# Two residual blocks on one core: the context's keys and values projected behind the MLP instead of ahead of it

### Which function is being tuned?

```python
# first block, its end
x = x + mixed @ w_out                                # S = 512 tokens, D = 1024
x = x + square(relu(rmsnorm(x, g_mlp) @ w_ff1)) @ w_ff2    # D_FF = 4096
# second block, its start
hc = ada_norm(ctx, norm1_g, shift_ctx, scale_ctx)    # M = 256 context tokens
k_ctx, v_ctx = hc @ w_in[:, 1536:1792], hc @ w_in[:, 1792:2048]
h = ada_norm(x, norm1_g, shift, scale)               # needs the MLP's output
proj = h @ w_in                                      # 14 tiles of 128 columns first
...                                                  # k_ctx, v_ctx are read in its attention
```

### Which lines change?

The context's four chunks move in the weight stream from behind `w_out` to behind `w_ff2`. The context's keys are projected around the sums of the second block's norm, its values around that norm's spread. The MLP's group begins behind the last chunk of `w_out`; its norm's sums and spread are issued inside the group, ahead of steps 8 and 17 of its 32. The group of `proj` goes through three k tiles with its first three chunks, where it went through two. Buffers are placed elsewhere, and the load of `window` waits for the last chunk of the values.

```diff
-    def group_unit(q, names, hi, lo, ready, cols=S, first=GROUP_FIRST):
+    GROUP_OF_THREE = [(k, i) for k in range(3) for i in range(3)] + [(k, 3) for k in range(3)]
+    def group_unit(q, names, hi, lo, ready, cols=S, first=GROUP_FIRST, beside={}):
...
-        for k, i in order:
+        for n, (k, i) in enumerate(order):
+            if n in beside:
+                beside[n](q)
...
-    chi, clo = place("ctxhi", 144, [P, KT, M], F32R), place("ctxlo", 152, [P, KT, M], F32R)
+    chi, clo = place("ctxhi", 182, [P, KT, M], F32R), place("ctxlo", 190, [P, KT, M], F32R)
...
@@ out_pe
-        for b in range(2):
-            q.wait_ge(*norm_ctx.tile(KT - 1))
-            tile_unit(q, ("ctxk", b), b, chi, clo, cols=M)
-        norm_mlp.total(q)
-        for n in range(2):
-            rows_unit(q, ("ctxv", n), 2, MT, chi, clo, 4 * n, MIX)
-            if n == 0:
-                norm_mlp.spread(q)
+    def ctx_keys_pe(q, b):
+        q.wait_ge(*norm_ctx.tile(KT - 1))
+        tile_unit(q, ("ctxk", b), b, chi, clo, cols=M)
+
+    def ctx_values_pe(q, n):
+        rows_unit(q, ("ctxv", n), 6, MT, chi, clo, 4 * n, MIX)
...
@@ out_act
-        for b in range(2):
-            split_high(q)
-            ... (copy of kctx)
+        split_high(q)
         norm_mlp.root(q)
-        split_high(q, 3)
         ... (copy of mlp_r)
-        ... (copy of vctx)
@@ mlp_pe
-                group_unit(q, up[:4], hhi, hlo, norm_mlp.tile)
+                group_unit(q, up[:4], hhi, hlo, norm_mlp.tile, beside={8: norm_mlp.total, 17: norm_mlp.spread})
...
+        ctx_keys_pe(q, 0)
         norm_tokens.total(q)
+        ctx_keys_pe(q, 1)
@@ proj_pe
+        ctx_values_pe(q, 0)
         norm_tokens.spread(q)
+        ctx_values_pe(q, 1)
         next(filters)
...
-                group_unit(q, [("proj", n) for n in range(4)], hhi, hlo, norm_tokens.tile)
+                group_unit(q, [("proj", n) for n in range(4)], hhi, hlo, norm_tokens.tile, first=GROUP_OF_THREE)
@@ proj_act
+        split_high(q)
+        ctx_keys_act(q, 0)
         norm_tokens.root(q)
         split_high(q)
+        ctx_keys_act(q, 1)
+        split_high(q, 2)
         for k in range(KT):
             q.wait_ge(*mix_dve.at("gains"))
             norm_tokens.high(q, k, hhi, mod[:, SH1 + k, 0:1])
+            if k == 0:
+                split_high(q)
+        ctx_values_act(q)
@@ sync_program
-        fetch(q, "window", window[:], t["window"])
...
         load_through(q, "proj", 4)
+        q.wait_ge(*used.at("ctxv", 1))
+        fetch(q, "window", window[:], t["window"])
@@ stream_plan
-    for b in range(2):
-        tile(("ctxk", b), "w_in_2", k_at + b * P)
-    rows(("ctxv",), "w_in_2", k_at + MIX, MIX)
     ... (w_ff1, w_ff2)
+    for b in range(2):
+        tile(("ctxk", b), "w_in_2", k_at + b * P)
+    rows(("ctxv",), "w_in_2", k_at + MIX, MIX)
```

More of the change, by code:

```diff
@@ L1160, in program @@
     ctx = place("ctx", 136, [P, KT, M])
-    chi, clo = place("ctxhi", 144, [P, KT, M], F32R), place("ctxlo", 152, [P, KT, M], F32R)
+    chi, clo = place("ctxhi", 182, [P, KT, M], F32R), place("ctxlo", 190, [P, KT, M], F32R)
     kctx, vctx = place("kctx", 198.25, [P, 2, M]), place("vctx", 200.25, [P, MT, MIX])
-    norm_ctx, norm_mlp = Norm("ctx", ctx, M, 191, sums=6, spread=6, preload=False), Norm("mlp", resid, S, 172)
+    norm_ctx, norm_mlp = Norm("ctx", ctx, M, 198.25, sums=6, spread=6, preload=False), Norm("mlp", resid, S, 172)
     mlp_r = place("mlp_r", 178, [P, S])
@@ L1179, in out_pe, with ctx_keys_act, ctx_values_act @@
                 tile_unit(q, ("w_out", i), slot_bank("w_out", i), mixhi, mixlo)
-        for b in range(2):
-            q.wait_ge(*norm_ctx.tile(KT - 1))
-            tile_unit(q, ("ctxk", b), b, chi, clo, cols=M)
-        norm_mlp.total(q)
-        for n in range(2):
-            rows_unit(q, ("ctxv", n), 2, MT, chi, clo, 4 * n, MIX)
-            if n == 0:
-                norm_mlp.spread(q)
+    def ctx_keys_pe(q, b):
[3 more added lines that the diff above has]
+        rows_unit(q, ("ctxv", n), 6, MT, chi, clo, 4 * n, MIX)
+    def ctx_keys_act(q, b):
+        q.wait_ge(*used.at("ctxk", b))
+        q.e.activation(kctx[:, b, :], bank[b][:, 0:M], ACT.Copy).then_inc(*ctx_act.up("k", b))
+        take(ctx_act, "ctxk", b)
+    def ctx_values_act(q):
+        q.wait_ge(*used.at("ctxv", 1))
+        for tt in range(MT):
+            q.e.activation(vctx[:, tt, :], bank[6 + tt][:, 0:MIX], ACT.Copy).then_inc(*ctx_act.up("v", tt))
+            take(ctx_act, "ctxv", "rows", tt)
     def mix_high(q, k):
@@ L1226, in out_act @@
             norm_mlp.square(q, i)
-        for b in range(2):
-            split_high(q)
-            q.wait_ge(*used.at("ctxk", b))
-            q.e.activation(kctx[:, b, :], bank[b][:, 0:M], ACT.Copy).then_inc(*ctx_act.up("k", b))
-            take(ctx_act, "ctxk", b)
+        split_high(q)
         norm_mlp.root(q)
-        split_high(q, 3)
         q.wait_ge(*norm_pe.at("mlp", "spread"))
@@ L1236, in out_act @@
         take(norm_act, "mlp", "r")
[L1237 to L1240, removed]
     def out_dve_program(q):
@@ L1270, in program @@
     ft = [place(f"ff_t{i}", 172 + 2 * i, [P, S]) for i in range(2)]
-    norm_tokens = Norm("tokens", resid, S, 182, bufs=3, sums=3, spread=4)
+    norm_tokens = Norm("tokens", resid, S, 168, bufs=3, sums=3, spread=4)
     def down_unit(q, name, n, nk, b0, hi, lo):
@@ L1447, in filters_dve @@
         q.wait_ge(*fl_pe.at("layer", 1))
+        q.wait_ge(*norm_tokens.tile(KT - 1))
         sine_dve(q, "sine 1", bank[5][0:64, :], cols[0:64, COL_AT["filt_b1"]:COL_AT["filt_b1"] + 1])
```

### Where does the old version spend its time?

The page is one execution under the profiler, slowest core; times in us unless marked ns, Lnnn a source line. Parts: engine busy times, 40 slices in busy tenths (PEclk is TensorE's granted clock), DMA queues, the critical chain, the costliest instruction groups (busy, mean ns, idle before and its releaser), DMA issues.

```text
span 2214.7 us, 23929 instructions
## 1 busy us (share of the span) xinstructions
PE 2133.3 (96%) x10030; PEld 1724.3 (78%) x10030; DVE 765.9 (35%) x1117; ACT 850.4 (38%) x1273; POOL 845.1 (38%) x351
## 2 busy tenths in 40 slices
PE   6999999999989999999999999997999998999998
PEld 5887777887767877888888886775888886888886
DVE  3002111861522233633012116778422235533202
ACT  4235553644633434434224223345423223333221
POOL 3432224542132723435444442432344442544441
PEclk9999999999999999999999999998999999999998
DMA  4322323231243523333333322231233331333331
GB/s 157 106 76 77 114 78 128 91 99 63 105 152 143 171 95 137 120 96 105 105 95 95 95 77 99 87 113 64 77 97 100 98 95 48 114 95 97 103 96 47
DMA packets 60545, 222.16 MB, mean 100 GB/s; under 512 B 6836, under 2 KB 7348, under 8 KB 60054
## 3 DMA queue, kind: packets, MB, share of 16 engines
q1 hardware_dynamic: 60438, 220.64, 30.5%
HBM read 218.51 MB, written 2.10 MB: 100 GB/s over the span
## 4 chain that ended last, share of the span: by engine, by line
PE 90%; DVE 6%; ACT 2%; issue 1%; DMA 1%; POOL 0%; DVEq 0%; ACTq 0%
PE bank L246 17%; PE bank L247 17%; PE bank L248 17%; PE bank L1285 4%; PE bank L1286 4%; PE bank L1287 4%; PE bank L267 2%; PE bank L285 2%; PE bank L287 2%; PE bank L286 2%; PE bank L268 2%; PE bank L269 2%; PE bank L543 2%; PE bank L333 1%; PE bank L418 1%; PE bank L771 1%
## 5 line engine op out<-in xcount | busy, mean ns | idle before, releaser
L226 POOL TENSOR_TENSOR wlo<-raw,whi 128x1024 fp32r<-128x1024 f32 x347 | 844.9, 2439 | 1334.2 <-ACT whi L221 1333.9
L246 PE MATMUL bank<-hhi,whi 128*128 128x512 f32 x1432 | 564.8, 394 | 5.7 <-DVE gu L2262 2.0
L248 PE MATMUL bank<-hhi,wlo 128*128 128x512 f32 x1432 | 558.1, 390 | 0.0
L247 PE MATMUL bank<-hlo,whi 128*128 128x512 f32 x1432 | 558.0, 390 | 0.0
L221 ACT ACTIVATE whi<-raw 128x1024 fp32r<-128x1024 f32 x347 | 364.7, 1053 | 438.4 <-PE bank L1287 198.5
L246 PEld LDWEIGHTS bank<-hhi,whi 128*128 128x128 f32 x1432 | 269.2, 188 | 67.2 <-issue 8.2
L247 PEld LDWEIGHTS bank<-hlo,whi 128*128 128x128 f32 x1432 | 269.3, 188 | 57.1 <-issue 1.9
L248 PEld LDWEIGHTS bank<-hhi,wlo 128*128 128x128 f32 x1432 | 269.2, 188 | 56.3
L1285 PE MATMUL bank<-ff_uhi,whi 128*128 128x512 f32 x256 | 99.6, 389 | 0.0
L1286 PE MATMUL bank<-ff_ulo,whi 128*128 128x512 f32 x256 | 99.6, 389 | 0.0
L1287 PE MATMUL bank<-ff_uhi,wlo 128*128 128x512 f32 x256 | 99.6, 389 | 0.0
(11 more groups left out here) (492 smaller groups left out, 3334.1 us busy)
## 6 DMA issues: line engine op xcount, KB each, us to landing
raw<-in_stream_dram SPq DMA_DIRECT2D x395, 512.0 KB, 3.5
x<-in_xT_dram SPq DMA_DIRECT2D x4, 512.0 KB, 5.3
resid<-in_xT_dram SPq DMA_DIRECT2D x1, 2048.0 KB, 8.8
out_dram<-result SPq DMA_DIRECT2D x4, 512.0 KB, 2.7
na_bias<-in_rpb_dram SPq DMA_DIRECT2D x2, 896.0 KB, 5.6
x_mem<-in_memT_dram SPq DMA_DIRECT2D x1, 1024.0 KB, 4.8
ctx<-in_ctxT_dram SPq DMA_DIRECT2D x1, 1024.0 KB, 6.3
consts<-in_consts_dram SPq DMA_DIRECT2D x1, 640.0 KB, 10.1
```

The lines of the kernel that those rows point to most:

```text
L226: q.e.tensor_tensor(wlo[c % SLOTS][:], raw[c % SLOTS][:], whi[c % SLOTS][:].bitcast(F32), ALU.subtract).then_inc(*lo_made.up(*NAMES[c]))
L246: e.matmul(out, wh[:, w], hi[:, k, 0:cols], start=(k == 0), stop=False)
L247: e.matmul(out, wh[:, w], lo[:, k, 0:cols], start=False, stop=False)
L248: i = e.matmul(out, wl[:, w], hi[:, k, 0:cols], start=False, stop=(k == KT - 1))
```

### What were the times without the change?

| of the profiled execution | value |
|---|---|
| time of this execution | 2216.5 us |
| span in the trace | 2214.7 us |
| mean granted TensorE clock | 0.982 |
| TensorE matmuls busy | 2133.3 us (96%) |
| VectorE, ScalarE, GpSimd busy | 765.9, 850.4, 845.1 us |
| TensorE's share of the chain that ended last | 90% |
| idle of TensorE ahead of the context keys, until `resid` L1258 | 2.6 us |
| idle of TensorE ahead of the MLP, until `vctx` L1239 | 1.4 us |
| from one 256-column context matmul to the next, from 964.34 us on | 0.12 us |
| the same from 961.18 to 963.7 us | 0.21 us |
| from one 512-column matmul to the next, at full clock | 0.23 us |

### What was predicted before the run?

TensorE was taken to bound the kernel at both places: 13.0 us saved ahead of the MLP, 5.8 more ahead of `proj`, net 7.2 less, 2221.4 to about 2214.3. It predicted 2214.5 us, range 2209.5 to 2219.5.

### What happened to the run time?

New time over old: 0.9979, so close to no change.

| | before | after |
|---|---|---|
| median of 15 runs | 2221.20 us | 2216.63 us |
| lowest to highest | 2215.85 to 2224.42 us | 2212.65 to 2220.57 us |
| ratio of the times, 95% interval | 1 | 0.9979 (0.9971 to 0.9987) |
| span of the profiled execution | 2214.7 us | 2213.6 us |
| time of that execution | 2216.5 us | 2215.4 us |

The change saves 0.21%, 4.6 us by the medians. The two profiled executions lie only 1.1 us apart, so they can't be read by their ends. They can be read by stretches between fixed points of TensorE's program. The next two fences give such points: one line for each tile, with least, median and longest duration in ns, then the first and the last start in us. First the kernel before (last matmul of `w_out`, last of `w_ff2`, second filter layer, first spectrum product), then the kernel after.

A forecast was written before the change was run, and what follows sets the result against it.

The forecast's parts named there:

- Ahead of the MLP: From the end of `w_out` to the MLP's group: 22.9 us go, 9.9 come back inside the group, 13.0 saved.
- two spells at a granted clock of one half: Inside the MLP's group: one after TensorE's idle of about 3 us, one with the sums, each costing 1.7 us.
- Norm's latency: MLP's norm inside the group: no separate gain; its sums, 2.6 us, and spread, 0.9, counted as coming back.
- Ahead of `proj`: From the MLP's end to `proj`'s group: 18.1 us with the context's matmuls in place of 12.3, 5.8 more.
- the one spell of half clock that was forecast: Between the MLP's end and `proj`'s group: one spell of half clock, costing 1.7 us of the 18.1.
- the quoted step: At `proj`: norm's root, diagonals and tiles hide behind context matmuls; three k tiles cover the tiles' 1.3 us pace.
- faster by over 0.2%: Whole kernel: faster by more than 0.2%, chance 0.74; within 0.2% had 0.18, slower by over 0.2% had 0.08.
- The way to slower that it named: Half-clock spells as long as the old one ahead of `proj`; three, each costing 3.5 us more, make about 2225 us.

### Why was the prediction right, and where a step of it was not?

The main cause of the measured gain: the context's four chunks, 11.5 us of matmuls, moved from a place where nearly all of it is paid to one where part of it hides. With the context's chunks left out, the kernel before takes 9.9 us less by the medians (9.3 by the ratio of the times); the kernel after without them takes 6.0 us less (4.4), and both kernels then take the same time (2210.33 and 2210.65 us). The two prices differ by 4 to 5 us, and that is the measured gain of 4.6. (Each price is uncertain by 3 to 4 us, as the intervals of the ratios show. The two kernels without the context are alike more closely than that: all ten of their runs lie between 2208.45 and 2212.43 us.)

**Ahead of the MLP: right.** The prediction said that the 22.9 us from the end of `w_out` to the MLP's group go and that 9.9 come back inside it, 13.0 saved; the trace shows 12.3 (the stretch from the end of `w_out` to the end of the MLP fell from 370.7 to 358.4 us). The parts came as they were named: TensorE idle for 3.06 us until the low part of the group's third chunk is made (3 forecast), the sums 2.69 us (2.6), the spread 0.86 (0.9), and two spells at a granted clock of one half. That the idle time brings the first spell was tested: with the chunk's high part made earlier in ScalarE's program, the idle time fell to 0.4 us and half-clock time in the 20 us around the group's start from 6.4 to 3.6 us. The time fell by 3.2 us, which the idle time alone would nearly account for, and the intervals of the two kernels overlap; so that the spell went with the idle time rests on that kernel's one trace, in which the stretch is 4.0 us shorter. The Trainium skill says in "TensorE: Matmul & The Clock Gate", section "HAM oscillation — how this bites in real kernels", that waits between bursts of matmuls bring the low clock back. The first spell agrees. The second stands behind the sums, 24 matmuls of one column, 2.7 us with hardly a wait between them, and stayed when the idle time was taken away, so by this trace waits are not all that brings the low clock back. Such sums don't always do it either. The sums of the second block's norm run between two chunks of context keys, with TensorE busy throughout. These are the windows around them, for the kernel after and then for the kernel after with the first norm's sums and spread ahead of the MLP's group (window, length, busy us of TensorE, its weight loads, VectorE, ScalarE and GpSimd, then granted clock, DMA share and GB/s):

```profile
1319.00:1333.00 14.00, 14.00 (x103) 13.61 (x101) 4.16 (x11) 6.01 (x10) 5.00 (x3) 0.88 0.66 233
```

```profile
1319.00:1333.00 14.00, 14.00 (x106) 13.34 (x105) 7.14 (x13) 6.63 (x10) 4.68 (x3) 1.00 0.55 188
```

The first has a spell of 3.4 us behind the sums, the second none. That the sums bring a spell was right for the MLP's norm in the traces taken; as a rule it isn't shown.

**Norm's latency: rightly given little.** The prediction counted the gain as the context's and gave the norm's place in the group no term of its own. With the sums and the spread ahead of the group instead, the kernel took 2217.65 us, 1.0 more than the kernel after and still less than the kernel before.

**Ahead of `proj`: the step that was too small.** The prediction wrote 18.1 us in place of 12.3, 5.8 more, and said that "the norm's root, diagonals and tiles hide behind the context's matmuls, and the order over three k tiles covers the tiles' pace of 1.3 us". The trace shows 6.9 more (41.3 in place of 34.4 us), with the one spell of half clock that was forecast: 0.96 over 42 us is 3.4 us of it, 1.7 lost. (With the norm ahead of the MLP's group this stretch had no spell and took 39.3 us; with the chunks split earlier it had one and took 40.8. Both wait 0.3 us for tiles there, so the spell is worth 1.5.) The missing 1.1 us is, in this profile, a wait that the quoted step had ruled out. TensorE's waits between 1300 and 1480 us in the kernel after (us in total, times, longest), and VectorE's and GpSimd's timelines where it arises:

```profile
PE bank L271 <- DVE hlo L385: 1.1, 2, 0.7
```

```profile
1335.11 2.88 DVE L385 SCALAR_TENSOR_TENSOR hlo<-tokens_sq,mod,hhi 128x512 fp32r<-128x512 f32 x1
1337.91 0.73 DVE L366 SCALAR_TENSOR_TENSOR tokens_sq<-resid,small,bank 128x512 f32<-128x512 f32 x1
1338.57 2.22 DVE L385 SCALAR_TENSOR_TENSOR hlo<-tokens_sq,mod,hhi 128x512 fp32r<-128x512 f32 x1
...
1341.37 0.74 DVE L385 SCALAR_TENSOR_TENSOR hlo<-tokens_sq,mod,hhi 128x512 fp32r<-128x512 f32 x1
```

```profile
1330.35 7.08 POOL L226 TENSOR_TENSOR wlo<-raw,whi 128x1024 fp32r<-128x1024 f32 x3 [4.69 <-ACT whi L221]
1337.62 2.62 POOL L226 TENSOR_TENSOR wlo<-raw,whi 128x1024 fp32r<-128x1024 f32 x1 [0.19 <-ACT whi L221]
```

The low parts of the first two tiles take 2.88 and 2.22 us where the later ones take 0.74. They are the two that fall beside GpSimd's subtractions, they end about 0.6 us after these (1337.99 and 1337.43, 1340.79 and 1340.24 us), and they read two operands from SBUF. The instruction that scales a tile, which takes one operand from PSUM, took 0.75 us beside the same subtractions. The context's chunks let the splits of `proj`'s first chunks run just then; before, GpSimd had ended by 1336.5 us and every such instruction took about 0.75. The Trainium skill says in "SBUF — State Buffer", section "Who interferes with whom", that a VectorE instruction with two SBUF inputs and a GpSimd instruction that reads SBUF take turns for whole instructions. By that rule the two long ones are waits for GpSimd's, and the trace agrees. The kernel after without the context's chunks agrees too: there GpSimd had ended by 1331.7 us, ahead of the first low part at 1333.2, and each took 0.75 us. That run took away more than GpSimd's work, so it doesn't single it out.

**Behind it: a term that was missing.** The prediction ended its sum at `proj`'s group. Behind the first filter product TensorE now runs at half clock for a while, and 1.6 to 3.3 us are lost between the second filter layer and the spectra. All three profiles with the context at the new place show it (76.8, 75.1 and 75.2 us for that stretch: the kernel after, with the norm ahead of the group, with the chunks split earlier), and none of the three without it there (73.5 each: the kernel before, and both kernels without the context). The wait of 1.7 us ahead of that product is the same in all six, so it isn't enough by itself. Neither is the later load of `window`, the order over three k tiles or VectorE's added wait ahead of the first sine, since the kernel with all of these and without the context has no such spell. What decides stays open, and two rivals stand beside the context's matmuls. The three without the spell had been at half clock for longer shortly before: from 1320 to 1345 us their granted clock is 0.80, 0.80 and 0.73, that of the three with it 0.93, 1.00 and 0.93. And it may be chance, as there is one profile of each kernel, and spells also come and go where all six do the same work, for instance far ahead of the change, here in the kernel after and in the one with the norm ahead of the group:

```profile
470.00:485.00 15.00, 15.00 (x74) 12.44 (x74) 8.54 (x9) 8.28 (x13) 6.18 (x3) 1.00 0.23 76
```

```profile
470.00:485.00 15.00, 15.00 (x67) 12.26 (x66) 9.25 (x10) 8.80 (x14) 4.94 (x3) 0.89 0.23 71
```

Together: 12.3 us saved, 4.9 to 6.9 and 1.6 to 3.3 given back, as the clock falls out; that is 2.1 to 5.8 us less by the traces, and 4.6 by the runs, whose interval is 2.9 to 6.4 us. The forecast of 2214.5 us was 2.1 us below the measured 2216.63. Its direction and range held. All three stretches missed to the same side, 0.7 us ahead of the MLP, 1.1 ahead of `proj` and the one that was not in the sum. The saving is 0.21% with an interval from 0.13% to 0.29%, so that it fell on the side of "faster by over 0.2%", to which the prediction gave 0.74, is partly luck. The way to slower that it named, spells of 10 us in three places, didn't come: the spells ahead of the MLP last about 3 us each.

### What carries over to other kernels?

Independent work is dear at a place where the busiest engine has no other wait to fill, and cheaper behind a long dependency; price it at both places by leaving it out of both kernels, which separates the move from all that was changed with it. Look at what else the moved work shifts: here it brought GpSimd's subtractions beside VectorE's two-operand ones, and a wait of 1.1 us with them. With 2.7 of the 3.1 us that TensorE waited taken away, the trace was 4.0 us shorter, as a spell of half clock went with it; so look for the weight preparation that stands one wait too late in an in-order engine's program.

### What did the runs show of the hardware?

- TensorE's granted clock fell to one half behind 24 one-column matmuls (2.7 us, busy by the records) with no idle time over 0.4 us around them, and stayed there for about 3 us of dense matmuls (the kernel with the chunks split earlier). Behind the same kind of sums between the context's keys it fell in two of three kernels and stayed full in the third.
- The same wait of 1.7 us was followed by half clock in three kernels and by full clock in three others. The three with half clock have the context's matmuls at the new place and little half clock just before it; whether either decides, or chance does, stays open.
- From 470 to 485 us, where all six kernels do the same work with TensorE busy for all 15 us, the granted clock was 1.00 in four profiles and 0.89 in two.
- VectorE's `scalar_tensor_tensor` on 128x512 with two operands in SBUF took 2.88 and 2.22 us beside GpSimd's subtractions and 0.74 us without them; the one with an operand in PSUM took 0.75 us beside them.
- Stretches with the same instructions differed by up to 6.2 us between profiled executions (957.6 to 963.8 us up to the end of `w_out`), so a change of 4.6 us isn't read from the ends of two profiles.
